# A hybrid block on eight cores: one carry bank for all heads of the stick-breaking attention, its outputs issued in pairs, five score banks

## What was changed

- The four heads share one carry bank of 128 rows: head h sums into rows h and 32 + h. It is copied once a tile, at the end of the tile's last unit, by ACT over 128 rows and by DVE over rows 32 to 63. The carry matmul reads 128 rows, one matmul a head in every unit. For that the constants go from 6 to 10 tiles.
- In a step PE now issues z(s+2), high triangle, low triangle, outputs, carry, totals.
- Outputs of one-head units are issued for two heads together, three steps behind the second one, in halves of the columns, alternating between the heads. Units of two and four heads keep their two steps, their outputs too in halves of at least 128 columns.
- The freed bank is a fifth score bank. The weights a have six buffers, which lie in `y`, instead of four of their own.
- ACT issues the carry copy, log(s+1), exp(s+2), weigh(s-1); DVE the low carry, then softplus(s+1).
- In `local` the scratch tile `m_sq` lies in the constants' space.

```diff
+STICK_CONSTS = 2 + 2 * SB_HEADS
...
-    RING = 4
-    NEG_TRI, TOTAL, TAKE, ZERO = 0, (1, 2), (3, 4), 5
+    RING, ZRING, ARING = 4, 5, 6
+    NEG_TRI, TOTAL, TAKE, ZERO = 0, range(1, 1 + H), range(1 + H, 1 + 2 * H), 1 + 2 * H
...
+    ends_tile = lambda n: 0 <= n < UNITS and units[n][1].stop == H and units[n][0] < TILES - 1
...
+    pairs, output_at = {}, {}
+    for n, (_, unit_heads, _, _) in enumerate(units):
+        if unit_heads.stop % 2 == 0:
+            pairs[n] = (n,) if len(unit_heads) > 1 else (n - 1, n)
+            output_at.setdefault(n + (2 if len(unit_heads) > 1 else 3), []).append(n)
...
+        a = [y[:, b, :] for b in range(ARING)]
...
-        carry = sb("carry", [HEAD, 2, OWN_TOKENS], F32R)
+        carry = sb("carry", [P, OWN_TOKENS], F32R)
...
-        z_ps, o_ps, c_ps = ps("z_ps", [P, RING, BANK]), ps("o_ps", [P, 2, OWN_TOKENS]), ps("c_ps", [P, 2, OWN_TOKENS])
+        z_ps, o_ps, c_ps = ps("z_ps", [P, ZRING, BANK]), ps("o_ps", [P, 2, OWN_TOKENS]), ps("c_ps", [P, OWN_TOKENS])
...
+                        if n >= ARING:
+                            act.wait_ge(av_done, n - ARING + 1)
+                        nc.scalar.activation(a[n % ARING][:, 0:width], bank(n)[:, 0:width], ACT.Exp).then_inc(weighed, 1)
...
-                        nc.scalar.activation(carry[:, pairs, c:], c_ps[0:HEAD, pairs, c:], ACT.Copy).then_inc(c_hi_done, 1)
...
+                    if ends_tile(n):
+                        i, _, c, _ = units[n]
+                        act.wait_ge(totalled, i + 1)
+                        nc.scalar.activation(carry[:, c:], c_ps[:, c:], ACT.Copy).then_inc(c_hi_done, 1)
...
-                    if narrow(s - 1):
-                        high_carry(s - 1)
+                    high_carry(s - 1)
...
+                    exp(s + 2)
...
-                    if not narrow(s - 1):
-                        high_carry(s - 1)
-                    exp(s + 2)
...
-                for bank in (o_ps[:, 0, :], o_ps[:, 1, :], c_ps[:, 0, :], c_ps[:, 1, :]):
...
+                for start_bank in (o_ps[:, 0, :], o_ps[:, 1, :], c_ps[:]):
...
-                            pe.wait_ge(weighed, n - RING + 1)
+                        if n >= ZRING:
+                            pe.wait_ge(weighed, n - ZRING + 1)
...
-                            mm = nc.tensor.matmul(o_ps[rows, h // 2, c:], values[group % KRING][:, t, h * HEAD:(h + 1) * HEAD], a[b][:, m * w:(m + 1) * w],
...
+                    i, _, c, _ = units[n]
+                    w = OWN_TOKENS - c
+                    group, t, part = i // KGROUP, KGROUP - 1 - i % KGROUP, max(w // 2, P)
+                    pe.wait_ge(weighed, n + 1)
+                    sources = [(u, h, a[u % ARING][:, m * w:(m + 1) * w]) for u in pairs[n] for m, h in enumerate(units[u][1])]
+                    for k in range(0, len(sources), 2):
+                        for at in range(0, w, part):
+                            for u, h, src in sources[k:k + 2]:
+                                mm = nc.tensor.matmul(o_ps[h % 2 * HEAD:(h % 2 + 1) * HEAD, h // 2, c + at:c + at + part], values[group % KRING][:, t, h * HEAD:(h + 1) * HEAD],
+                                                      src[:, at:at + part], start=False, stop=True, skip_group_check=True)
+                                if h == units[u][1].stop - 1 and at + part == w:
+                                    mm.then_inc(av_done, 1)
...
+                    nc.tensor.matmul(bank(s)[:, 0:width], rounded[:, NEG_TRI, :], sp_hi[b][:, 0:width], start=False, stop=False, skip_group_check=True)
+                    pe.wait_ge(lo_done, s + 1)
+                    pe.wait_ge(lo_rest_done, s + 1)
+                    mm = nc.tensor.matmul(bank(s)[:, 0:width], rounded[:, NEG_TRI, :], sp_lo[b][:, 0:width], start=False, stop=True, skip_group_check=True)
+                    for n in output_at.get(s, ()):
+                        output(n)
...
-                    for part in (sp_hi, sp_lo):
...
+                        pe.wait_ge(c_done, i)
+                    c1 = P if diagonal else 0
+                    for m, h in enumerate(heads):
+                        if i and c + c1 < OWN_TOKENS:
+                            mm = nc.tensor.matmul(bank(s)[:, m * w + c1:(m + 1) * w], rounded[:, TAKE[h], :], carry[:, c + c1:], start=False, stop=True, skip_group_check=True)
+                        if diagonal:
+                            mm = nc.tensor.matmul(bank(s)[:, m * w:m * w + P], ident[:], hidden[:], start=False, stop=True, skip_group_check=True)
+                    mm.then_inc(summed, 1)
...
+                    if i < TILES - 1:
+                        for m, h in enumerate(heads):
+                            of_head = slice(m * w, (m + 1) * w)
+                            if narrow(s):
+                                mm = nc.tensor.matmul(c_ps[:, c:], raw[:, TOTAL[h], :], sp_[b][:, of_head], start=False, stop=True, skip_group_check=True)
+                                continue
+                            nc.tensor.matmul(c_ps[:, c:], rounded[:, TOTAL[h], :], sp_hi[b][:, of_head], start=False, stop=False, skip_group_check=True)
+                            mm = nc.tensor.matmul(c_ps[:, c:], rounded[:, TOTAL[h], :], sp_lo[b][:, of_head], start=False, stop=True, skip_group_check=True)
+                    if ends_tile(s):
...
-                    output(s - 2)
-                output(UNITS - 2)
-                output(UNITS - 1)
+                for s in range(UNITS, UNITS + 3):
+                    for n in output_at.get(s, ()):
+                        output(n)
...
-                        nc.vector.tensor_tensor(carry[32:HEAD, pairs, c:], c_ps[32:HEAD, pairs, c:], carry[32:HEAD, pairs, c:].bitcast(F32), ALU.subtract).then_inc(c_done, 1)
+                    if ends_tile(n):
+                        i, _, c, _ = units[n]
+                        dve.wait_ge(c_hi_done, i + 1)
+                        nc.vector.tensor_tensor(carry[32:HEAD, c:], c_ps[32:HEAD, c:], carry[32:HEAD, c:].bitcast(F32), ALU.subtract).then_inc(c_done, 1)
...
-                    if narrow(s - 1):
-                        low_carry(s - 1)
+                    low_carry(s - 1)
...
-                    if not narrow(s - 1):
-                        low_carry(s - 1)
...
-        c[[h, 32 + h], 3 + h, :] = -1
+        c[[h, 32 + h], 1 + SB_HEADS + h, :] = -1
...
```

More of the change, by code:

```diff
@@ L1023, in _ @@
                 pe.wait_ge(rounded_done, 1)
-                for bank in (o_ps[:, 0, :], o_ps[:, 1, :], c_ps[:, 0, :], c_ps[:, 1, :]):
-                    nc.tensor.matmul(bank, rounded[:, ZERO, :], rounded[:, 0:4, :].rearrange("p a b -> p (a b)"), start=True, stop=True)
+                for start_bank in (o_ps[:, 0, :], o_ps[:, 1, :], c_ps[:]):
+                    nc.tensor.matmul(start_bank, rounded[:, ZERO, :], rounded[:, 0:4, :].rearrange("p a b -> p (a b)"), start=True, stop=True)
                 def z(n):
@@ L1033, in z @@
                             pe.wait_ge(kv_in[group % KRING], 48 * (group // KRING + 1))
-                        if n >= RING:
-                            pe.wait_ge(weighed, n - RING + 1)
+                        if n >= ZRING:
+                            pe.wait_ge(weighed, n - ZRING + 1)
                         for m, h in enumerate(heads):
-                            stationary, out = keys[group % KRING][:, h, t * P:(t + 1) * P], z_ps[:, b, m * w:(m + 1) * w]
+                            stationary, out = keys[group % KRING][:, h, t * P:(t + 1) * P], bank(n)[:, m * w:(m + 1) * w]
                             if narrow(n):
@@ L1066, in _ @@
                     pe.wait_ge(hi_done, s + 1)
-                    if i:
[L1069 to L1076, removed]
-                            pe.wait_ge(c_done, copy_of[i - 1, h // 2] + 1)
-                            if c + c1 < OWN_TOKENS:
-                                nc.tensor.matmul(z_ps[:, b, m * w + c1:(m + 1) * w], rounded[0:HEAD, TAKE[h % 2], :], carry[:, h // 2, c + c1:],
-                                                 start=False, stop=True, skip_group_check=True)
@@ L1082, in _ @@
-                    for part in (sp_hi, sp_lo):
-                        if part is sp_lo:
-                            pe.wait_ge(lo_done, s + 1)
-                            pe.wait_ge(lo_rest_done, s + 1)
-                        mm = nc.tensor.matmul(z_ps[:, b, 0:width], rounded[:, NEG_TRI, :], part[b][:, 0:width], start=False, stop=part is sp_lo, skip_group_check=True)
-                        if part is sp_lo:
-                            if diagonal:
-                                for m in range(len(heads)):
-                                    mm = nc.tensor.matmul(z_ps[:, b, m * w:m * w + P], ident[:], hidden[:], start=False, stop=True, skip_group_check=True)
-                            mm.then_inc(summed, 1)
-                        if narrow(s):
-                            for m, h in enumerate(heads if part is sp_hi else []):
```

(17 more changed lines are left out.)

43 lines of the change are left out of this document (10 added, 33 removed).

## The program it belongs to

```python
def block(args):                       # one block of 128 queries
    q_blk, blk = args
    z = jnp.einsum('bhqd,bhkd->bhqk', q_blk, kf) * scale
    q_pos = blk * SB_BLOCK + jnp.arange(SB_BLOCK)
    before = key_pos[None, :] < q_pos[:, None]
    u = jnp.where(before, jax.nn.log_sigmoid(-z), 0.0)
    rem = lax.cumsum(u, axis=3, reverse=True) - u
    a = jnp.where(before, jnp.exp(jax.nn.log_sigmoid(z) + rem), 0.0)
    return jnp.einsum('bhqk,bhkd->bhqd', a, vf)
```

## Baseline

| | us |
|---|---|
| median of 3 runs | 1110.84 (1110.77 to 1113.45) |
| span of the profiled execution, slowest core (core 3) | 1105.7 |
| spans of the other cores | 1087.9 to 1105.6 |
| PE busy | 1005.2 (91%) |
| DVE busy | 594.9 (54%) |
| ACT busy | 453.2 (41%) |
| POOL busy | 104.1 (9%) |

### Its profile

The page is one execution under the profiler, slowest core; times in us unless marked ns, Lnnn a source line. Parts: engine busy times, 40 slices in busy tenths (PEclk is TensorE's granted clock), DMA queues, the critical chain, the costliest instruction groups (busy, mean ns, idle before and its releaser), DMA issues. The chain is left out here.

```text
span 1105.7 us, 15200 instructions; the slowest of 8 cores (1087.9 to 1105.7 us)
## 1 busy us (share of the span) xinstructions
PE 1005.2 (91%) x6136; PEld 846.1 (77%) x6136; DVE 594.9 (54%) x959; ACT 453.2 (41%) x782; POOL 104.1 (9%) x128
## 2 busy tenths in 40 slices
PE   1779999999999999998999994799999999976977
PEld 1779999999999999998888894687655444435755
DVE  5556556666666655542563204657765666554521
ACT  3423433434333333332435211157766666662220
POOL 0000000000000000000000002123222222211000
PEclk9899999999999999999889996999999999996989
DMA  3522322232222332232224717936321150005110
GB/s 109 181 77 97 124 80 82 96 101 102 84 97 78 124 104 97 96 106 96 87 91 139 190 59 256 227 85 180 97 76 29 29 102 1 1 13 90 45 49 39
DMA packets 60453, 105.38 MB, mean 95 GB/s; under 512 B 9632, under 2 KB 45344, under 8 KB 57824
## 3 DMA queue, kind: packets, MB, share of 16 engines
q1 hardware_dynamic: 60384, 104.42, 31.2%
HBM read 69.73 MB, written 29.16 MB: 89 GB/s over the span
## 5 line engine op out<-in xcount | busy, mean ns | idle before, releaser
L347 PE MATMUL a_chan_ps<-a_h_hi,a_wc_hi 128*128 128x256 f32 x640 | 186.3, 291 | 11.1 <-DVE a_h_lo L141 8.5
L348 PE MATMUL a_chan_ps<-a_h_lo,a_wc_hi 128*128 128x256 f32 x640 | 182.0, 284 | 0.0
L349 PE MATMUL a_chan_ps<-a_h_hi,a_wc_lo 128*128 128x256 f32 x640 | 181.8, 284 | 0.0
L361 PE MATMUL a_tok_ps<-a_wt_hi,a_h_hi 128*128 128x264 f32 (+1 forms) x512 | 160.1, 313 | 7.4 <-DVE a_wt_lo L383 7.3
L362 PE MATMUL a_tok_ps<-a_wt_lo,a_h_hi 128*128 128x264 f32 (+1 forms) x512 | 159.2, 311 | 0.0
L363 PE MATMUL a_tok_ps<-a_wt_hi,a_h_lo 128*128 128x264 f32 (+1 forms) x512 | 159.1, 311 | 0.0
L347 PEld LDWEIGHTS a_chan_ps<-a_h_hi,a_wc_hi 128*128 128x128 f32 x640 | 123.7, 193 | 12.5 <-DVE a_h_lo L141 9.2
L348 PEld LDWEIGHTS a_chan_ps<-a_h_lo,a_wc_hi 128*128 128x128 f32 x640 | 123.8, 193 | 0.4
L349 PEld LDWEIGHTS a_chan_ps<-a_h_hi,a_wc_lo 128*128 128x128 f32 x640 | 123.6, 193 | 0.0
L361 PEld LDWEIGHTS a_tok_ps<-a_wt_hi,a_h_hi 128*128 128x128 f32 x512 | 97.1, 190 | 8.1 <-DVE a_wt_lo L383 7.8
L1129 DVE SCALAR_TENSOR_TENSOR s_e<-s_e,s_z_ps 128x512 f32<-128x512 f32 (+1 forms) x88 | 56.2, 639 | 79.0 <-ACT s_e L991 78.1
(11 more groups left out here) (254 smaller groups left out, 1816.2 us busy)
## 6 DMA issues: line engine op xcount, KB each, us to landing
a_xt<-in_x_view SPq DMA_DIRECT2D x16, 1024.0 KB, 4.9
tok<-a_tok SPq DMA_DIRECT2D x16, 652.0 KB, 3.0
b_w_raw<-in_w_own SPq DMA_DIRECT2D x20, 512.0 KB, 3.5
i_k_space<-ks SPq DMA_DIRECT2D x32, 256.0 KB, 4.3
km<-a_km_tok SPq DMA_DIRECT2D x16, 384.0 KB, 2.7
r_v<-tok SPq DMA_DIRECT2D x3, 1552.0 KB, 15.7
r_km<-km SPq DMA_DIRECT2D x3, 1536.0 KB, 9.6
ks<-a_ks_hi SPq DMA_DIRECT2D x16, 256.0 KB, 2.6
```

What stands on the lines that cost most here:

```text
L347: nc.tensor.matmul(out, wc_hi[:, i, k, :], hi[:, k, :], start=(k == 0), stop=False)
L348: nc.tensor.matmul(out, wc_hi[:, i, k, :], lo[:, k, :], start=False, stop=False)
L349: mm = nc.tensor.matmul(out, wc_lo[:, i, k, :], hi[:, k, :], start=False, stop=(k == KC - 1))
L361: nc.tensor.matmul(out, hi[:, k, t], wt_hi[half][:, k, :], start=(k == 0), stop=False)
```

## Measured

Faster: a run takes 4.6% less time than it did.

The changed kernel takes 1061.13 us (median of 4 runs, 1060.52 to 1063.48), the kernel before 1112.14 on the same chip: ratio 0.9543, 95% interval 0.9509 to 0.9577. Forecast were 1058 us, 1045 to 1075. Its profiled execution took 1060.82 us, 1.8 us more than its span of 1059.0 (slowest core 0).

What follows compares the result with a forecast made beforehand. PE was taken to bound the stick-breaking stage. Terms -26.0 -1.5 -25.0 -4.2 +1.1 +0.7 +1.5 = -53.4 us took the span from 1105.7 to 1052.3; with 5.1 around it, 1058 us, range 1045 to 1075.

Steps and rivals of the forecast that it cites:

- Two of four changes of shape vanish: On PE, a carry matmul reading 128 rows removes two of four tile-shape changes per one-head unit, 0.39 us.
- The walk through a tile: Latencies followed through four one-head units: POOL's low part 0.15 us late, cycle about 9.1 us at 512 columns, 7.25 at 384.
- The cover of the carry chain: At head 0's carry matmul, z, triangle and outputs hide the carry copies; without the reordering 1.3 us would show per tile.
- The fifth bank: A fifth score bank only frees z from waits that PE does not show now: 0.
- What is added: Extra costs: first totals +0.9, rounding +0.5, one start matmul fewer -0.3, constants' transfer +0.7, diagonal tiles +1.5 us.
- Time around the span: The 5.1 us between profiled span 1105.7 and median 1110.84, held fixed and added to the forecast span.
- (a): Rival: nothing waits in the stage, so the whole 65.4 us less 2 of start is gained, 1047 us; chance 0.13.
- (b): Rival: the chain of a unit takes the bound everywhere, 16 us less gain, 1074 us; chance 0.19.
- (c): Rival: output pairs do not overlap once split in halves, 21 us less 5 of stalls, 1074 us; chance 0.05.
- (d): Rival: PE, with gaps at each tile, loses its granted clock; 1140 us if half the stage ran low; chance 0.03.
- (e): Rival: the passes of an output pair stand one behind the other, 6 us less gain, 1064 us; chance 0.03.
- (f): Rival: the change does nothing because PE was not the bound; chance under 0.01.

Runs made afterwards that it cites:

- e10: Changed kernel with the carry matmul reading 64 rows instead of 128: 1078.11 us, ratio 0.9686, stage 226.9 us.
- e1: Changed kernel with every unit's output issued by itself, whole, two steps behind, not in pairs: 1090.39 us, ratio 0.9827, stage 242.1 us.
- e7: Kernel before with only the outputs in pairs and the six weight buffers in y: 1078.10 us, ratio 0.9711, stage 229.2 us.
- e3: Changed kernel with the outputs issued behind the totals instead of ahead of the carry matmul: 1060.35 us, ratio 0.9540, stage 209.5 us.
- e5: Changed kernel with four score banks in the ring instead of five: 1065.43 us, ratio 0.9581, stage 212.6 us.
- e6: Changed kernel with ACT's old order, weights of s-1 ahead of exp(s+2): 1060.72 us, ratio 0.9557, stage 208.6 us.
- e2: Changed kernel with the outputs of a pair issued whole, not in halves of the columns: 1058.57 us, ratio 0.9527, stage 208.8 us.
- e11: Changed kernel with last block's values loaded during the stick-breaking stage, POOL's low-part share 4/16, two-head units' outputs issued for four heads together: 1042.55 us, ratio 0.9380.

## Review

### Why the prediction was right, point by point, and where it was not

- **PE is the bound, and the work taken from it is time.** Held. Spacing 0.23, block of 1.00, and their sum gave 0.93 a unit at 512; measured 0.92 (3.21 to 2.29). The sum for two units as written, 14 x 0.23 and 1.21, is 4.43; the 4.47 that the walk uses has 0.233 for the spacing.
- **Two of four changes of shape vanish; outputs of two heads for one.** Held, by e10 and by e1 and e7. Of the stage's gain nearly two thirds are the pairs and one third the shape.
- **The walk through a tile.** Its cycle at 512, 9.1, was measured as 9.20, with the delay at the low part of head 1. At 384 I scaled the engines' latencies by POOL's ratio; that term was too small: 7.43 (carry matmul at 820.03 to carry matmul at 827.46, core 0) instead of 7.25 a tile, and the tiles at both seams of the stretch cost more (8.2 and 8.8 us in the mean of the cores, 10.5 and 11.1 before). 22.9 us gained, not 25.0. The late low part at 384, the second line 0.54 behind the first instead of 0.17:

```profile
824.44 0.34 PE L1076 MATMUL s_z_ps<-s_sp_hi,i_rounded 128*128 128x384 f32 x1
824.98 0.44 PE L1079 MATMUL s_z_ps<-s_sp_lo,i_rounded 128*128 128x384 f32 x1 [0.20 <-POOL s_sp_lo L1113]
```

- **Last tile.** Its four units gave 2.4 us between the weights, forecast 1.5.
- **Two-head units.** 0.24 gained a unit, forecast 0.26. Four-head units: 0.9 us in all, forecast 0, inside the ends. Their four carry matmuls of 128 columns take 0.49 with the first weight load (next totals at 734.92, core 3); I had put 0.44:

```profile
734.43 0.66 PE L1088 MATMUL s_z_ps<-s_carry,i_rounded 128*128 128x128 f32 x4
734.92 1.10 PE L1097 MATMUL s_c_ps<-s_e,i_raw 128*128 128x128 f32 x8
```

- **The cover of the carry chain.** This step was wrong: the outputs ahead of the carry matmul were to hide 1.3 us a tile; e3 shows the carry matmul late by 0.66, and a loss in two-head units. The 1.3 is the whole time of the two copies (0.21 to 1.50 in the walk); by the same walk PE wants the carry at 0.93 when no output stands ahead, so it would be 0.6 late. It did not enter the sum.
- **The fifth bank.** Priced at 0, worth 3.8 us of stage in e5. That PE shows no wait for a bank in the kernel before did not carry over to a faster PE. The sum did not suffer, as the walk assumed a z that never waits for its bank, which holds with the fifth one.
- **What is added.** At the start I had 1.1 us. Of this the rounding's 0.5 lies ahead of the stage, which begins when the rounding has ended (it took 1.27 us instead of 0.84, as forecast); 0.6 was to be in the stage, and the parts give 2.3 (55.8 us gained between first and last weights, 53.5 in the stage). That term was too small. Some 0.9 of the 2.3 is only where the cut is made: ACT now issues the exp of unit 3 ahead of the first weights, and in e6, with the old order, these come 0.9 earlier while the stage is the same. Which part of the rest is the totals, now behind mask and low part, isn't shown. For diagonal tiles I had 1.5, which no run takes apart from the seams. For the transfer of the constants I took 0.7; the starts of the stage are 712.1 before and 710.7 to 713.7 in the others, which can't show it.
- **Time around the span.** I held it at the 5.1 us between span and median, and this term was wrong: the changed kernel has 1.8 us around its span, and so has the kernel before (1.8 to 1.9 in the executions with both figures). The other 3.3 is that its profiled execution was faster than its median. The misses go opposite ways by luck: the slowest core's span fell 6.7 us less than forecast (1059.0 for 1052.3), and 3.3 are made up here; so 1058 for 1061 is closer than the steps deserve. The stage alone is the better test: 54.6 forecast (53.4 and the 0.7 and 0.5 that lie ahead of it), 53.5 measured.

Of the rivals, (a) is excluded by the waits for the low part and by 53.5 where it has 63, (b) by unit times 2.29 and 1.91, (c) by the block of 1.01 for two heads and by e1, (d) by the clock of 1.00, (e) by that block and by e2, (f) by the gain.

### What to carry to other kernels

When TensorE is gapless, read the distance from start to start of its matmuls, subtract the plain spacing of the same width, and look at what is left: here 0.60 of 3.21 us stood at changes of tile shape, and an operand padded with zeros to the full 128 rows was cheaper than half of it. Matmuls with 64 output rows should be collected until there is one for each half of the columns, and as many of them as possible behind one change of shape. Then walk the slowest loop through all engines in one repeat of the pattern; it put the remaining stall at its place and the cycle within 0.2 us. But a buffer or an order that costs nothing while one engine is slow has to be priced again for the faster one, as the fifth bank shows.

### What the runs showed of the hardware that I had not expected

Matmuls on opposite column halves of the array run side by side whether they come in halves of 256 columns or whole with 512 (e2: stage 208.8 both ways), and for four heads of 128-column pieces 16 instructions take 1.02 (e11). The two passes of one head do not hold up the other head's (e2: starts at 883.103, 883.109, 883.583, 883.589). Four matmuls of 128 fp32r columns with weights of their own take 0.49 us, the first load counted, about 0.12 each. A carry matmul on 64 rows between matmuls on 128 costs more than one padded with zeros to 128: the two distances behind it are 0.42 and 0.33 in e10, 0.24 and 0.24 in the changed kernel.
